# HGRN2 heads: output normalisation split off and stepped through the next head's loop, elementwise work moved between engines

### What is the reference?

```python
logf = jnp.log(lb + (1.0 - lb) * jax.nn.sigmoid(fl))
kh   = (1.0 - lb) * jax.nn.sigmoid(-fl)
qs   = jax.nn.silu(qh)

def step(S, inp):                       # one chunk of 64 tokens
    qc, kc, vc, fc = inp
    b = jnp.cumsum(fc, 2)
    D = jnp.exp(jnp.where(causal, b[..., :, None, :] - b[..., None, :, :], -jnp.inf))
    A = jnp.einsum('bhtk,bhsk,bhtsk->bhts', qc, kc, D)
    o = A @ vc + (qc * jnp.exp(b)) @ S
    kd = kc * jnp.exp(b[:, :, -1:] - b)
    S_new = jnp.exp(b[:, :, -1])[..., None] * S + jnp.einsum('bhsk,bhsv->bhkv', kd, vc)
    return S_new, o

oh = rmsnorm(oh, h_norm) * jax.nn.silu(zh)      # per head, then into mix
y  = x + concat([hm, oh]) @ w_out
```

### Which lines change?

`post(h)` is split in two. `post_sample(h)`, the sample part, stays behind the loop, second pass only. `postg(h)` becomes a generator and is stepped through the first blocks of `loop(h + 1)`, three steps after each block; only when it is used up does `chain(h + 2)` begin, also three steps after each block. The output tile `Oh` gets a second buffer; `On` gets a tile of its own in the form of `SQ2`.

In the chain, `A2` goes from VectorE to ScalarE. The factor `exp(b_last - b)`, before a subtraction on VectorE and a third Exp on ScalarE, becomes a product on GpSimd of `exp(-b)` with the decay `DECH`. The copy into `KB` goes from VectorE to ScalarE. `exp(-b)` is written to `A1` instead of over `A4`, and there are more yields.

```diff
-                Oh = sbt(s3, "Oh", [64, 16, 128], F32)
+                Ohs = [sbt(s3, "Oh%d" % i, [64, 16, 128], F32) for i in range(2)]
...
-                    V(lambda e: e.tensor_scalar(out=A2[:, 0:W], in0=A1[:, 0:W], scalar1=nhomlc[:, h:h + 1], scalar2=homlc[:, h:h + 1],
-                                                op0=ALU.mult, op1=ALU.add), r=["A1", "lbk"], w=["A2"])
+                    A(lambda e: e.activation(out=A2[:, 0:W], in_=A1[:, 0:W], func=AF.Identity, scale=nhomlc[:, h:h + 1], bias=homlc[:, h:h + 1]),
+                      r=["A1", "lbk"], w=["A2"])
+                    yield
...
-                    A(lambda e: e.activation(out=A4[:, 0:W], in_=A3[:, 0:W], func=AF.Exp, scale=-1.0), r=["A3", "QT" + sfx, "QTf" + sfx, "DECH" + sfx], w=["A4"])
-                    G(lambda e: e.tensor_tensor(out=KHAT[:, 0:W], in0=A2[:, 0:W], in1=A4[:, 0:W], op=ALU.mult), r=["A2", "A4"], w=["KHAT" + sfx])
-                    yield
-                    b3 = A3[:, 0:1024].rearrange("p (c t) -> p c t", t=64)
-                    V(lambda e: e.tensor_tensor(out=A1[:, 0:1024].rearrange("p (c t) -> p c t", t=64),
-                                                in0=b3[:, :, 63:64].to_broadcast([128, 16, 64]), in1=b3, op=ALU.subtract),
-                      r=["A3", "A1"], w=["A1"])
+                    A(lambda e: e.activation(out=A1[:, 0:W], in_=A3[:, 0:W], func=AF.Exp, scale=-1.0), r=["A3", "A1"], w=["A1"])
+                    yield
+                    G(lambda e: e.tensor_tensor(out=KHAT[:, 0:W], in0=A2[:, 0:W], in1=A1[:, 0:W], op=ALU.mult), r=["A2", "A1"], w=["KHAT" + sfx])
+                    yield
+                    G(lambda e: e.tensor_tensor(out=A1[:, 0:1024].rearrange("p (c t) -> p c t", t=64),
+                                                in0=A1[:, 0:1024].rearrange("p (c t) -> p c t", t=64),
+                                                in1=DECH[:, 0:16].unsqueeze(2).to_broadcast([128, 16, 64]), op=ALU.mult),
+                      r=["A1", "DECH" + sfx, "KHAT" + sfx], w=["A1"])
...
-                    A(lambda e: e.activation(out=A1[:, 0:W], in_=A1[:, 0:W], func=AF.Exp), r=["A1"], w=["A1"])
+                    yield
                     G(lambda e: e.tensor_tensor(out=KTT[:, 0:W], in0=A2[:, 0:W], in1=A1[:, 0:W], op=ALU.mult), r=["A2", "A1"], w=["KTT"])
...
-                    V(lambda e: e.tensor_copy(out=KB[64:128, :, :], in_=bbf(b)[64:128, :].rearrange("p (i k) -> p i k", i=8)),
+                    yield
+                    A(lambda e: e.activation(func=AF.Copy, out=KB[64:128, :, :], in_=bbf(b)[64:128, :].rearrange("p (i k) -> p i k", i=8)),
...
+                def postg(h):
...
+                    G(lambda e: e.tensor_tensor(out=SQ[:], in0=Oh[:].rearrange("p c v -> p (c v)"), in1=Oh[:].rearrange("p c v -> p (c v)"),
+                                                op=ALU.mult), r=[ohk], w=["SQ"])
+                    yield
+                    V(lambda e: e.tensor_reduce(out=ssh[0:64, 0:16], in_=SQ[:].rearrange("p (c v) -> p c v", v=128), axis=AX.X, op=ALU.add),
+                      r=["SQ"], w=["ssh"])
+                    yield
+                    A(lambda e: e.activation(out=ssh[0:64, 0:16], in_=ssh[0:64, 0:16], func=AF.Ln, scale=1.0 / 128.0, bias=epsc[0:64, 0:1]),
+                      r=["ssh", "epsc"], w=["ssh"])
+                    A(lambda e: e.activation(out=ssh[0:64, 0:16], in_=ssh[0:64, 0:16], func=AF.Exp, scale=-0.5), r=["ssh"], w=["ssh"])
+                    yield
+                    G(lambda e: e.tensor_tensor(out=On, in0=Oh[:], in1=ssh[0:64, 0:16].unsqueeze(2).to_broadcast([64, 16, 128]), op=ALU.mult),
+                      r=[ohk, "ssh"], w=["On"])
+                    yield
+                    b = nb()
+                    for c in range(16):
+                        TR(bbf(b)[:, c * 64:(c + 1) * 64], On[0:64, c, :], identb[0:64, 0:64], ["On", "identb"], [bk(b)], c == 15)
+                    yield
+                    V(lambda e: e.scalar_tensor_tensor(out=mixB[:, h, 0:1024], in0=bbf(b)[:, 0:1024], scalar=hncol[:, h:h + 1],
+                                                       in1=ZS[:, 0:1024], op0=ALU.mult, op1=ALU.mult),
+                      r=[bk(b), "consts", "ZS" + sfx], w=["mixB_%d" % h])
+                    yield
...
+                gp = None
                 for h in range(8):
                     gc = chain(h + 1) if h < 7 else None
                     for _ in loop(h):
-                        if gc is not None:
-                            next(gc, None)
+                        if gp is not None:
+                            for _k in range(3):
+                                if next(gp, "done") == "done":
+                                    gp = None
+                                    break
+                        elif gc is not None:
+                            for _k in range(3):
+                                if next(gc, "done") == "done":
+                                    gc = None
+                                    break
...
-                    post(h)
+                    if has_s:
+                        post_sample(h)
+                    gp = postg(h)
```

More of the change, by code:

```diff
@@ L953, in build_program @@
                 ATsb = [sbt(s3, "ATsb%d" % i, [128, 128], BF16) for i in range(2)]
-                Oh = sbt(s3, "Oh", [64, 16, 128], F32)
+                Ohs = [sbt(s3, "Oh%d" % i, [64, 16, 128], F32) for i in range(2)]
                 SQ = sbt(s3, "SQ", [64, 2048], BF16)
-                On = sbt(s3, "On", [64, 16, 128], BF16)
+                SQ2 = sbt(s3, "SQ2", [64, 2048], BF16)
+                On = SQ2[:, :].rearrange("p (c v) -> p c v", v=128)
                 ssh = sbt(s3, "ssh", [128, 20], F32)
@@ L1005, in chain @@
                     A(lambda e: e.activation(out=A4[:, 0:W], in_=A3[:, 0:W], func=AF.Exp), r=["A3"], w=["A4"])
+                    yield
                     G(lambda e: e.tensor_tensor(out=QT[:, 0:W], in0=QS[:, 0:W], in1=A4[:, 0:W], op=ALU.mult), r=["QS", "A4"], w=["QT" + sfx])
-                    G(lambda e: e.tensor_tensor(out=QTf[:, 0:1024], in0=QS[:, 0:1024], in1=A4[:, 0:1024], op=ALU.mult), r=["QS", "A4"], w=["QTf" + sfx])
                     A(lambda e: e.activation(func=AF.Copy, out=DECH[:, 0:16].unsqueeze(2),
@@ L1014, in chain @@
                     yield
-                    A(lambda e: e.activation(out=A4[:, 0:W], in_=A3[:, 0:W], func=AF.Exp, scale=-1.0), r=["A3", "QT" + sfx, "QTf" + sfx, "DECH" + sfx], w=["A4"])
-                    G(lambda e: e.tensor_tensor(out=KHAT[:, 0:W], in0=A2[:, 0:W], in1=A4[:, 0:W], op=ALU.mult), r=["A2", "A4"], w=["KHAT" + sfx])
+                    G(lambda e: e.tensor_tensor(out=QTf[:, 0:1024], in0=QS[:, 0:1024], in1=A4[:, 0:1024], op=ALU.mult), r=["QS", "A4"], w=["QTf" + sfx])
                     yield
-                    b3 = A3[:, 0:1024].rearrange("p (c t) -> p c t", t=64)
@@ L1019, in chain @@
-                    V(lambda e: e.tensor_tensor(out=A1[:, 0:1024].rearrange("p (c t) -> p c t", t=64),
-                                                in0=b3[:, :, 63:64].to_broadcast([128, 16, 64]), in1=b3, op=ALU.subtract),
-                      r=["A3", "A1"], w=["A1"])
-                    if has_s:
[L1023 to L1026, removed]
@@ L1028, in chain @@
+                    if has_s:
+                        G(lambda e: e.tensor_tensor(out=A1[:, 1024:1152].rearrange("p (c t) -> p c t", t=8),
+                                                    in0=A1[:, 1024:1152].rearrange("p (c t) -> p c t", t=8),
+                                                    in1=DECH[:, 16:32].unsqueeze(2).to_broadcast([128, 16, 8]), op=ALU.mult),
+                          r=["A1", "DECH" + sfx, "KHAT" + sfx], w=["A1"])
+                    yield
                     G(lambda e: e.tensor_tensor(out=KTT[:, 0:W], in0=A2[:, 0:W], in1=A1[:, 0:W], op=ALU.mult), r=["A2", "A1"], w=["KTT"])
@@ L1078, in loop @@
                                    [bk(bo)], True)
-                        A(lambda e: e.activation(func=AF.Copy, out=Oh[:, 2 * i:2 * i + 2, :],
-                                                 in_=banks[bo][0:64, 0:256].rearrange("p (c v) -> p c v", c=2)), r=[bk(bo)], w=["Oh"])
+                        A(lambda e: e.activation(func=AF.Copy, out=Ohs[p_][:, 2 * i:2 * i + 2, :],
+                                                 in_=banks[bo][0:64, 0:256].rearrange("p (c v) -> p c v", c=2)), r=[bk(bo)], w=["Oh%d" % p_])
@@ L1081, in loop @@
                         yield
-                def post(h):
+                def postg(h):
+                    B = HB[h % 2]
+                    p_ = h % 2
+                    ZS = B["ZS"]
+                    Oh = Ohs[p_]
+                    ohk = "Oh%d" % p_
+                    sfx = "%d" % p_
+                    G(lambda e: e.tensor_tensor(out=SQ[:], in0=Oh[:].rearrange("p c v -> p (c v)"), in1=Oh[:].rearrange("p c v -> p (c v)"),
[18 more added lines that the diff above has]
```

(10 more changed lines are left out.)

### Where does the old version spend its time?

How to read it: one execution, slowest core, us unless ns; L and a number is a source line. 1 busy time by engine, 2 the same in 40 slices (tenths; PEclk the granted TensorE clock), 3 DMA queues, 4 the chain that set the end, 5 groups by cost and what they waited for, 6 DMA issues and landing times.

```text
span 2265.8 us, 20556 instructions; the slowest of 8 cores (2244.7 to 2265.8 us)
## 1 busy us (share of the span) xinstructions
PE 1167.6 (52%) x6018; PEld 578.9 (26%) x6018; DVE 733.8 (32%) x1571; ACT 552.0 (24%) x1059; POOL 459.2 (20%) x333
## 2 busy tenths in 40 slices
PE   3475348755555552747653222587544355444438
PEld 3132123322222221323331111243222223222213
DVE  2127542122222321241275444231223333333303
ACT  2231233332222220133322100143322232222102
POOL 0000013243333321001000000142324322333200
PEclk9987568866666665868875555698675667756569
DMA  3410025511111113533000122444122022210163
GB/s 114 56 10 1 0 19 47 66 14 14 15 14 14 17 17 64 132 121 50 4 1 1 58 97 95 85 49 54 26 41 53 20 53 33 53 39 20 48 143 118
DMA packets 151042, 106.24 MB, mean 47 GB/s; under 512 B 90803, under 2 KB 135475, under 8 KB 150806
## 3 DMA queue, kind: packets, MB, share of 16 engines
q0 software_dynamic: 104432, 48.77, 16.3%
q1 hardware_dynamic: 46502, 56.17, 8.3%
HBM read 117.78 MB, written 26.98 MB: 64 GB/s over the span
## 4 chain that ended last, share of the span: by engine, by line
PE 42%; DVE 16%; issue 13%; DMA 11%; POOL 10%; ACT 6%; DVEq 1%; SPq 0%; POOLq 0%; ACTq 0%
PE bank L27 42%; DMA s_wst<-w_in 3%; DMA s_wout<-w_out 3%; POOL s_On L27 3%; POOL s_SQ L27 3%; DVE s_SF L27 2%; DMA s_Cst<-sC 2%; DVE s_ssh L27 2%; DVE s_Abig L27 2%; ACT s_Abig L27 1%; DVE s_ATsb L27 1%; DMA sCo<-s_Cst 1%; POOL s_KTT L27 1%; DVE s_Cst L27 1%; POOL s_tmpS L27 1%
## 5 line engine op out<-in xcount | busy, mean ns | idle before, releaser
L27 PE MATMUL bank<-s_xnT,s_wst 128*128 128x512 bf16 (+1 forms) x1920 | 410.6, 377 | 64.4 <-DMA s_wst<-w_in 53.3
L27 PEld LDWEIGHTS bank<-s_xnT,s_wst 128*128 128x128 bf16 x1920 | 183.2, 104 | 276.8 <-issue 130.0
L27 POOL DMA_DIRECT2D s_wst<-w_in x88 | 79.1, 907 | 593.2 <-DVE bar_tile L27 317.0
L27 DVE SCALAR_TENSOR_TENSOR s_SF<-s_SF,s_DECH,bank 128x128 f32<-128x128 f32 x256 | 88.9, 347 | 270.5 <-PE bank L27 270.5
L27 PE MATMUL bank<-s_SF,s_QTf 128*64 128x128 f32 x496 | 139.2, 377 | 48.9 <-DVE s_SF L27 48.9
L27 PE MATMUL bank<-s_vtok,s_ATsb 128*64 128x128 bf16 (+1 forms) x264 | 73.0, 277 | 159.2 <-DVE s_ATsb L27 145.9
L27 POOL TENSOR_TENSOR s_QT<-s_QS,s_Abig 128x1024 bf16<-128x1024 bf16 (+1 forms) x16 | 36.0, 2250 | 485.2 <-ACT s_DECH L27 256.3
L27 ACT ACTIVATE s_Oh<-bank 64x256 f32<-64x256 f32 x128 | 48.0, 375 | 336.7 <-PE bank L27 335.9
L27 PE MATMUL bank<-s_wout,s_mixA 128*128 128x512 bf16 x272 | 67.6, 393 | 75.4 <-DMA s_wout<-w_out 75.4
L27 PE MATMUL bank<-s_identb,s_On 64*128 64x64 bf16 x256 | 16.1, 236 | 153.3 <-POOL s_On L27 153.3
L27 DVE TENSOR_TENSOR s_ATsb<-bank,s_mask 128x128 bf16<-128x128 f32 x128 | 36.3, 284 | 170.5 <-PE bank L27 170.4
(11 more groups left out here) (226 smaller groups left out, 2068.9 us busy)
## 6 DMA issues: line engine op xcount, KB each, us to landing
s_wst<-w_in POOLq DMA_DIRECT2D x80, 256.0 KB, 5.8
s_xt<-x SPq DMA_DIRECT2D x17, 512.0 KB, 3.6
s_xr<-x SPq DMA_DIRECT2D x17, 512.0 KB, 3.8
y<-s_yt POOLq DMA_DIRECT2D x17, 512.0 KB, 2.9
s_wst<-w_in POOLq DMA_DIRECT2D x8, 1024.0 KB, 9.1
s_wout<-w_out POOLq DMA_DIRECT2D x8, 1024.0 KB, 23.8
s_Cst<-sC SPq DMA_DIRECT2D x8, 1024.0 KB, 5.4
sCo<-s_Cst SPq DMA_DIRECT2D x8, 1024.0 KB, 4.5
```

The source lines that it names most:

```text
L27: f = lambda e: getattr(e, name)(*a, **k)
```

### How long did it take before?

| what | us |
|---|---|
| time, median of 2 (lowest, highest) | 2294.64 (2274.42, 2314.85) |
| time of the profiled execution | 2267.36 |
| its span, slowest core | 2265.8 |
| PE busy | 1167.6 (52%) |
| DVE busy | 733.8 (32%) |
| ACT busy | 552.0 (24%) |
| POOL busy | 459.2 (20%) |

### Faster or slower?

The edit cost 0.71% of the run time.

| | before | after |
|---|---|---|
| time, median of 34 and 35 runs, us | 2267.57 | 2282.55 |
| ratio to before, 95% interval | 1 | 1.0071 [1.0057, 1.0085] |
| span of the profiled execution, us | 2265.8 | 2279.4 |
| its HGRN2 stage, first pass, core 3, us | 484.8 | 469.4 |
| its HGRN2 stage, second pass, core 3, us | 624.0 | 652.6 |

The change makes the kernel slower by 0.7%, some 16 us. The stages run from one barrier to the next, each read from one profiled execution, and all stage and head numbers from here on are of core 3 unless another is named, since cores reach a stage at different times. The first pass gains 15 us, the second loses 29.

The account below looks back on a forecast made before the run. It took no engine as full: TensorE standing in line for the others sets a head's period. About 32 us from the first pass and 5 us from the second made 37 us off some 2270: 2235 us, between 2185 and 2280.

Parts of the forecast that it names:

- a gain of 0 to 1.5 us: Second pass, each head: the gain left once the state's cast and copies become exposed; about 5 us in all.
- The wait for the normalised output: HGRN2 heads: some 11.7 us a head for TensorE; stepped through the next loop, 6 us left, 5.5 us saved.
- The chain squeezed into five blocks: First pass, last five blocks of a loop: a charge of 3 us a head for longer KTT wait and blocks outrunning projections.
- The two last heads: The last heads: no gain, as nothing follows to hide their normalisation.
- Two instructions off VectorE: VectorE's queue in the HGRN2 heads: taking two instructions out saves about 2 us more a head.
- The slower side: GpSimd's longer queue makes KTT over 8 us later in each head: about 2320 us; chance 0.07 of slower by over 2%.

### Why was the prediction wrong?

It forecast 2235 us, 37 us less; the kernel took 2282.55 against 2267.57, 0.7% more. It had the first pass 32 us shorter and the second 5 us; the HGRN2 stages came out 15 us shorter and 29 us longer.

The main cause: stepping the normalisation through the next loop pushed the chain for the head after that into the last five of the loop's eight blocks, in lumps of three steps, and took away the wait under which the sample part had been prepared. Both losses are shown by undoing them alone with the normalisation left hidden. With the chain's steps spread over blocks 1 to 7 the ratio to before fell from 1.0071 to 0.9838. With the sample state loaded and cast ahead of the wait for `KTT` it fell to 0.9919. With both it was 0.9677, 3.2% faster than the kernel before, and the two effects add up. In the second pass they took back 31.0 and 34.0 us, each about the whole loss of that pass, since the hidden wait did bring its share.

Two terms of the prediction's sum failed. It gave the engine moves 2 us a head, and they measured nothing. It gave a head of the second pass a gain of 0 to 1.5 us, and it lost 3.0.

Point by point:

- The wait for the normalised output would mostly go, with some 6 us a head left of 11.7: right. TensorE's wait for it fell from 153.3 to 47.0 us. What is left of a head's share is 2.2 us of mask behind the sum of squares, 1.9 of waiting, 1.0 of transposes and about 1 behind the gating.
- The chain squeezed into five blocks costs 3 us a head in the first pass, as a later `KTT` and slower blocks: about right in size there, but neither part of it carried it. A head of the first pass gained 2.3 us, and 2.8 with the engine moves undone (the elementwise work back on the engines that had it). Of the 5.7 or so that the hidden wait brought, that leaves some 3 us of cost, an estimate. `KTT` hardly matters: its wait rose by 1.7 us a head in the first pass, but with the engine moves undone it was 1.9 us as before, and in the second pass it was 77.5 us before and 76.1 after. TensorE's busy time, where slower blocks would show, rose by only 3.7 us over the whole first pass. What grew is the stall of a block's mask `ATsb`, the product that VectorE masks for TensorE at the head of each block. Behind Ln and the cumulative sum it rose from 2.88 to 5.64 us in the first pass. In the second, `A2`, a 1.28 us table load, Ln and the sum came into one gap between blocks, and the mask stood behind the sum for 7.3 us, where two stalls of 1.65 and 3.32 had been. The Trainium skill's page "Perfetto Trace Analysis", section on the TensorE instruction, calls the queues of VectorE, ScalarE and GpSimd strictly first in, first out. The trace agrees: the mask started at 1771.13, as the sum ended, though its product was ready at 1764.34. Spreading the projections alone gave back 0.0112 of the time, moving Ln a block ahead of the sum another 0.0121.
- In the second pass a gain of 0 to 1.5 us a head, with the 1.89 us cast and the copies exposed and Ln and the sum in one gap: failed in sign. A head went from 71.7 to 74.7 us. The prediction named these parts and sized them too low. TensorE waited 3.4 us for the cast in the middle heads, because two copies of 1.0 us each and one of 0.3 stand ahead of it in ScalarE's queue, and 8 to 9 us in the first and the last, which had no wait for `KTT` to cover the state's load: 37.4 us in all. With one of the long copies back on VectorE it was still 36.8, as the cast then waited for the load. The gap of Ln and the sum is the 7.3 us stall above. And the same 1776 matmuls took 16.3 us longer, at a mean granted clock of 0.62 instead of 0.67.
- The two last heads gain nothing: too kind. At the end of the second pass the normalisation of the last head came after its sample part, and the stretch from the issue of the last state's store to the barrier grew from 7.5 to 13.8 us. No run took this part away. With the 3.0 us of each of seven heads it makes up most of the 29.
- Two instructions off VectorE save 2 us a head: failed. The engine moves alone measured 0.9984 with an interval from 0.9948 to 1.0020. In the first pass the mask's short stalls shrank, but the wait for `KTT` rose from 1.88 to 3.32 us and the stall behind the sum from 2.88 to 3.35. A head stayed at 54.6 us. In the order of the change they brought nothing either: without them the ratio was 1.0061 against 1.0071. At 2 us for seven heads this term is 14 of the 17 us by which the first pass fell short.
- The slower side was given as `KTT` coming over 8 us later in each head. The kernel did end slower, but not by that way.

### What carries over to other kernels?

When an exposed piece of work is stepped into a loop that already carries another, price what it displaces: which steps of the other now meet in one gap, and what had been prepared under the old wait. Where engines take their instructions in order, steps that wait for each other should be recorded at least one block apart, and loads and casts ahead of the wait that can cover them. A pipelining that brings nothing can still be sound: here the same split, with the chain's steps spread and the sample state loaded and cast earlier, went from 0.7% slower to 3.2% faster.

### What did the runs show of the hardware?

In this kernel, the blocks between and just behind the pieces of the projections ran at TensorE's high clock, and the rest of a head's blocks at the low one. A block between two pieces took 2.4 us with a granted clock of 1.00, one without projections ahead of it 3.2 us with 0.50; about 1 us of either is waiting for VectorE. The projections cost about the same in a burst and spread: 13.39 us in the kernel after, 7.07, 5.34 and 1.50 in the kernel before, and 6.69, 5.34 and 1.50 with only the projections of the change spread, one piece after a block. Over the second pass the same matmuls were 16.3 us busier in the kernel after.
